# A decoder block on eight cores: modulation weights by column groups, keys and values behind them slice by slice

## The chip, the cores and the metric

The kernel runs on the 8 cores of one Trainium2 chip. The metric is the device time of the slowest core, in microseconds. Each core computes one block of 128 queries.

## What is computed

A hybrid decoder block on 1024 tokens of width 1024, in fp32. What matters here is its start:

```
mod = silu(c) @ w_ada + b_ada;  sh1, sc1, g1, sh2, sc2, g2 = split(mod, 6)
h = rmsnorm(x, norm1_w) * (1 + sc1) + sh1
cq, k, v, ki, wi, rq, rf, ri, rg, gates = split(h @ w_in)
cq = rmsnorm(cq);  q, qi = cq @ w_uq, cq @ w_uq_idx
score = sum over heads of relu(qi . ki) * wi;  attention over the 256 best keys, with a bias by distance
```

A gated linear recurrence runs on rq, rf, ri; both branches are gated, projected and followed by a SwiGLU layer.

## The kernel before

Each core holds x rotated so that its own tokens are tile 7 of 8, and computes h, keys, values, index keys and the recurrence's inputs for all tokens, the rest for its own 128. A product in fp32 quality is made of three matmuls (`product`, L866): each operand is rounded by ScalarE (`split_hi`, L436), the rest is taken by VectorE or GpSimd (`split_lo`, L445), and hi·hi, hi·lo, lo·hi are summed.

The order on each engine is written out by hand, as one program per engine, with semaphores between them. Weights are loaded in chunks by SyncE's queue alone (L467 to L509). A chunk goes to a slot and its load waits for the slot's former tenant to be used; rounded pieces go to a ring of four places and wait likewise (`before`).

The stage that the change touches: ScalarE squares the eight tiles of x (L645), VectorE scales them (L1259), TensorE turns them with transposes (L883 to L890), ScalarE copies them to `h_raw` (L652). VectorE sums silu(c) times the eight row blocks of the first 2048 modulation columns (L1262 to L1269) into `acc_e`, TensorE sums over partitions by 16 products with ones (L896), VectorE adds the bias and gain (L1271) and modulates h by slices of 128 features (L1283). ScalarE rounds each slice (L663); the rests of slices 3 and 6 are GpSimd's (L540), the others VectorE's (L1280). TensorE then makes the first projection (cq, wi, index keys; L902 to L913), then keys and values (L927), between them four products that reverse the bias rows (L922) and the up-projections of cq (L955, L960), whose inputs are prepared beside keys and values. Then come the index logits (L964), their sum on VectorE (L1336), the lower bound's softmax (L1305, L1339) and the 32-step search for the threshold (`search`, L1353). VectorE's queue has the wait for the lower bound's load (L1304) ahead of the rest of the index queries (L1309), for which the logits wait.

## Time and profile before

| | us |
|---|---|
| median of 3 runs (lowest, highest) | 525.98 (524.24, 526.71) |
| the profiled execution, span of its slowest core | 531.7 |
| spans of its cores | 527.5 to 531.7 |
| busy: TensorE, VectorE, ScalarE, GpSimd | 434.1, 377.6, 253.3, 220.7 |

The times are of runs without the profiler. Of the profiled execution the page gives the span alone, from first to last instruction of a core; no other time stands beside it.

### The profile page before, as it was taken

Reading aid. Unit: us, or ns where it says so; the run is one execution under the profiler, and the core shown is the slowest. Engines: PE = TensorE matmul, PEld = TensorE weight load, DVE = VectorE, ACT = ScalarE, POOL = GpSimd, SP = SyncE. Lnnn points to the kernel's source line nnn. Section 1 sums busy time; section 2 is a strip of 40 time slices with the busy share of each in tenths; the row PEclk is TensorE's granted clock in tenths of the full one; section 3 lists DMA queues with packets and bytes.
Section 4 is the critical chain, followed back from the end, with each engine's and each line's share of the span. In section 5 each row is a group of like instructions: output and inputs, shape, how many; then the busy total and the mean of one; then the engine's idle time right before and its main releaser. Section 6 shows DMA issues by size and latency. Waiting matters only on the chain.

```text
span 531.7 us, 5284 instructions; the slowest of 8 cores (527.5 to 531.7 us)
## 1 busy us (share of the span) xinstructions
PE 434.1 (82%) x1973; PEld 349.7 (66%) x1973; DVE 377.6 (71%) x439; ACT 253.3 (48%) x330; POOL 220.7 (42%) x116
## 2 busy tenths in 40 slices
PE   1308669999997999618999895979679899999994
PEld 0308547887885888416656784868458788888883
DVE  0493971258999999997899657473883696865665
ACT  2903542238017200852646485534723658666662
POOL 1001471112148799730798175530901243533340
PEclk9966689999997999877999897979968788888887
DMA  8999722040175621933540589512509299889961
GB/s 253 340 279 303 218 79 80 0 158 1 64 236 174 238 80 52 286 137 112 206 158 1 178 254 316 202 41 86 203 30 317 111 305 330 270 289 294 339 234 39
DMA packets 23539, 96.95 MB, mean 182 GB/s; under 512 B 1893, under 2 KB 5080, under 8 KB 17370
## 3 DMA queue, kind: packets, MB, share of 16 engines
q1 hardware_dynamic: 23514, 96.62, 56.0%
q8 instruction: 15, 0.25, 0.2%
q14 instruction: 10, 0.08, 0.0%
HBM read 96.08 MB, written 0.54 MB: 182 GB/s over the span
## 4 chain that ended last, share of the span: by engine, by line
PE 42%; DVE 36%; issue 8%; ACT 7%; DMA 5%; POOL 1%; SPq 1%; DVEq 0%; ACTq 0%; POOLq 0%
PE pp L868 10%; PE pp L870 10%; PE pp L869 10%; DVE region L1355 8%; DVE ss L1358 6%; DVE rounded L451 4%; DVE region L1326 3%; PE pp L1121 3%; PE pp L1129 2%; DMA region<-in_w_ffn_down 2%; DMA region<-in_w_ada 2%; DVE region L1269 2%; PE pp L1063 2%; DVE rounded L1280 2%; DVE region L1283 1%
## 5 line engine op out<-in xcount | busy, mean ns | idle before, releaser
L868 PE MATMUL pp<-rounded,rounded 128*128 128x512 f32 (+3 forms) x420 | 179.1, 430 | 35.3 <-DVE rounded L451 13.9
L451 POOL TENSOR_TENSOR rounded<-region,rounded 128x1024 fp32r<-128x1024 f32 (+2 forms) x39 | 97.0, 2496 | 185.9 <-ACT rounded L443 185.9
L869 PE MATMUL pp<-rounded,rounded 128*128 128x512 f32 (+3 forms) x420 | 171.1, 410 | 0.0
L870 PE MATMUL pp<-rounded,rounded 128*128 128x512 f32 (+3 forms) x420 | 171.0, 410 | 0.0
L443 ACT ACTIVATE rounded<-region 128x1024 fp32r<-128x1024 f32 (+2 forms) x124 | 119.8, 1016 | 84.2 <-DMA region<-in_w_in 47.6
L451 DVE TENSOR_TENSOR rounded<-region,rounded 128x1024 fp32r<-128x1024 f32 (+1 forms) x85 | 126.6, 1530 | 27.5 <-ACT rounded L443 27.3
L868 PEld LDWEIGHTS pp<-rounded,rounded 128*128 128x128 f32 (+1 forms) x420 | 86.4, 207 | 63.8 <-issue 29.5
L869 PEld LDWEIGHTS pp<-rounded,rounded 128*128 128x128 f32 (+1 forms) x420 | 86.9, 207 | 17.6 <-issue 2.2
L870 PEld LDWEIGHTS pp<-rounded,rounded 128*128 128x128 f32 (+1 forms) x420 | 86.3, 206 | 17.4
L546 POOL TENSOR_TENSOR region<-region 128x2048 f32<-128x2048 f32 x9 | 41.0, 4556 | 47.8 <-ACT region L704 34.5
L863 PE MATMUL pp<-ident,region 128*128 128x128 f32 x114 | 19.5, 335 | 29.9 <-issue 13.8
L1355 DVE TENSOR_SCALAR_CACHE_REDUCE region<-region,ss 128x1024 bf16<-128x1024 f32 x32 | 40.9, 1278 | 0.9
L863 PEld LDWEIGHTS pp<-ident,region 128*128 128x128 f32 x114 | 17.1, 176 | 33.8 <-issue 14.6
L1358 DVE SCALAR_TENSOR_TENSOR ss<-ss 128x1 int32<-128x1 int32 x31 | 29.6, 956 | 1.1
L704 ACT ACTIVATE region<-region,c_act 128x2048 f32<-128x2048 f32 x9 | 18.0, 1998 | 23.3 <-DMA region<-in_w_ada 23.3
L1121 PE MATMUL pp<-region 128*128 128x128 f32 x128 | 19.6, 317 | 10.5 <-DVE region L1451 10.5
L1121 PEld LDWEIGHTS pp<-region 128*128 128x128 f32 x128 | 18.2, 226 | 13.1 <-DVE region L1451 12.7
L1269 DVE SCALAR_TENSOR_TENSOR region<-region,c_act 128x2048 f32<-128x2048 f32 x7 | 16.5, 2355 | 3.1 <-DMA region<-in_w_ada 2.6
L590 POOL TENSOR_TENSOR region<-region 128x256 f32<-128x256 f32 x7 | 8.6, 1226 | 23.9 <-DVE region L1395 23.9
L758 ACT ACTIVATE region<-region,cmask 128x1024 f32<-128x1024 f32 x8 | 9.2, 1148 | 19.2 <-DVE cmask L1460 19.1
L1129 PE MATMUL pp<-region 128*64 128x128 f32 x128 | 16.2, 284 | 0.9 <-DVE region L1467 0.9
L1467 DVE COPY region<-pp 128x512 f32<-128x512 f32 x8 | 5.5, 692 | 15.8 <-PE pp L1121 15.8
(216 smaller groups left out, 509.2 us busy)
## 6 DMA issues: line engine op xcount, KB each, us to landing
region<-in_w_ada SPq DMA_DIRECT2D x24, 1024.0 KB, 8.9
region<-in_w_in SPq DMA_DIRECT2D x17, 1024.0 KB, 6.3
region<-in_w_gate_up SPq DMA_DIRECT2D x16, 1024.0 KB, 7.6
region<-in_w_ffn_down SPq DMA_DIRECT2D x11, 1024.0 KB, 10.9
region<-in_w_gate_up SPq DMA_DIRECT2D x8, 768.0 KB, 5.9
region<-in_x SPq DMA_DIRECT2D x9, 512.0 KB, 6.8
region<-in_w_out SPq DMA_DIRECT2D x4, 1024.0 KB, 14.8
region<-in_w_branch_rec SPq DMA_DIRECT2D x2, 1024.0 KB, 8.8
```

The costliest lines, as they stand in the source:

```text
L443: act.activation(p["hi"], p["raw"], ACT.Copy).then_inc(hi_ready, 1)
L451: engine.tensor_tensor(p["lo"], p["raw"], p["hi"].bitcast(F32), ALU.subtract).then_inc(lo_dve if name == "dve" else lo_pool, 1)
L546: pool.tensor_tensor(acc, acc, chunks[("ada2", 2 * k + part)]["dst"][:, 0, :], ALU.add).then_inc(ada_pool, 1)
L863: last = pe.transpose(dst[:, c * P:(c + 1) * P], a, ident[:, :])
L868: pe.matmul(out, ah, bh, start=start, stop=False)
L869: pe.matmul(out, ah, bl, start=False, stop=False)
L870: return pe.matmul(out, al, bh, start=False, stop=stop)
L1121: last = pe.matmul(bank[4 + x][:, c * P:(c + 1) * P], wide[h % 2][:, (4 * x + c) * P:(4 * x + c + 1) * P], diag[h % 2], start=True, stop=True)
L1129: last = pe.matmul(bank[7][HD * g:HD * (g + 1), r * P:(r + 1) * P], v_tok[:, c, HD * g:HD * (g + 1)], pT[h % 2][:, c, :], start=c == 0, st ...
L1269: dve.scalar_tensor_tensor(acc_e, c["dst"][:, 0, :], c_act[:, k:k + 1], acc_e, ALU.mult, ALU.add).then_inc(ada_summed, 1)
L1355: link(dve.tensor_scalar(chosen[r % 2], score, bound.bitcast(F32), None, ALU.is_ge, ALU.add, accum_out=count))
L1358: link(dve.scalar_tensor_tensor(bound, bound, 1 << (30 - r), drop, ALU.bitwise_xor, ALU.bitwise_xor))
```

## The change

The first 2048 modulation columns come in four groups, each of 256 columns of shift and 256 of scale, in two chunks of four row blocks. VectorE sums group by group (`modulation_rows`), TensorE makes four products with ones for a group (`modulation`), VectorE modulates two slices of h (`modulated`). The first projection and keys and values come in pairs of slices behind each group, with own slots (F, K) and a ring of four places; the modulation of group g + 1 stands ahead of the products of group g. GpSimd takes the rests of slices 0, 2, 4 and 6. x is not scaled: TensorE multiplies each tile with a diagonal of 1/rms, and half of the squares go to VectorE. The reversal of the bias is replaced by two DMAs through DRAM that skew the rows. The norm of cq and the up-projections come after keys and values. The up-projection's weights lie where x was; the lower bound's load waits for their use. The diff, cut:

```
+PAIR = 2 * (W_FIRST + 2 * P)
+GROUPS = KD // 2
...
-    brow, flip, vrows, cqn = at(O_VV + 1024, 384)[0:NH, :], at(O_VV + 1536, P), at(O_VV + 1664, P), at(O_VV + 1792, LORA)
-    acc_e, acc_l = at(O_ACC, 2 * D), at(O_ACC, 4 * D)
+    x_diag, sq_junk = at(O_VV + 3072, NT, P), at(O_ACC, D)
+    brow, vrows, cqn = at(O_VV + 1024, 384)[0:NH, :], at(O_VV + 1664, P), at(O_VV + 1792, LORA)
+    acc_e = [at(O_ACC + HALF * i, 2, 2 * P) for i in range(2)]
+    acc_l = at(O_ACC, 4 * D)
...
+    offsets["X"] = O_X + 5120
+    for i in range(3):
+        offsets[f"F{i}"], offsets[f"K{i}"] = O_ADA + PAIR * i, O_ADA + PAIR * i + 2 * W_FIRST
+    signals = {"F0": "B0", "F1": "B1", "F2": "B2", "K0": "B3", "K1": "B4", "K2": "B5"}
...
+    PAIR_RING = [O_ACC + D, O_ACC + D + 2 * W_FIRST, O_ACC + D + PAIR, O_ACC + D + PAIR + 2 * W_FIRST]
...
-    for k in range(KD):
-        chunk(("ada1", k), f"A{k % 4}", (1, 2 * D), rows_of(w_ada, k, 1, 0, 2 * D), summed=(ada_summed, k + 1))
...
+    for g in range(GROUPS):
+        for half in range(2):
+            src = w_ada[half * HALF:(half + 1) * HALF, 0:2 * D].rearrange("(k p) (two c) -> p k two c", p=P, two=2)
+            chunk(("ada1", 2 * g + half), ("R0", "R1", "A2", "A3")[(2 * g + half) % 4], (4, 2, 2 * P), [src[:, :, two, g * 2 * P:(g + 1) * 2 * P] for two in range(2)],
+                  summed=(ada_summed, 2 * g + half + 1))
+        chunk(("first", g), f"F{g % 3}", (2, W_FIRST), rows_of(T["w_first"], 2 * g, 2, 0, W_FIRST), [2 * W_FIRST], PAIR_RING, ("pool",))
+        chunk(("kv", g), f"K{g % 3}", (2, 2 * P), rows_of(w_in, 2 * g, 2, C_K, 2 * P), [4 * P], PAIR_RING, ("pool",))
+    tenant["A0"] = tenant["A1"] = (ring_used, 2 * GROUPS)
+    for o in FIRST_RING:
+        split_tenant[o] = None
+    chunk("uq", "X", (4, 512), T["w_both_uq"].rearrange("(k p) c -> p k c", p=P), [SLOT])
...
-    H_LO_POOL = (3, 6)
+    H_LO_POOL = (0, 2, 4, 6)
+    H_LO_PLACE = {2: 0, 4: 2, 6: 4, 7: 6}
...
+                if name == ("ada2", 4):
+                    sp.wait_ge(brow_stored, 16)
+                    sp.dma_start(bass.AP(skew_d.tensor, 0, [[P * 513, NH], [513, P], [1, 384]]), bias_d.rearrange("h (o j) -> h o j", o=1).broadcast_to([NH, P, 384])).then_inc(brow_stored, 16)
+                if name == ("ada2", 8):
+                    sp.wait_ge(brow_stored, 32)
+                    sp.dma_start(bias8[:, :, :], bass.AP(skew_d.tensor, P - 1, [[512, P], [P * 513, NH], [1, 256]])).then_inc(bias_loaded, 16)
                 if c["before"]:
                     reader, value = c["before"]
                     sp.wait_ge(reader, value)
-                sp.dma_start(c["dst"], c["src"]).then_inc(slot_full[c["slot"]], 16)
+                if isinstance(c["src"], list):
+                    for two in range(2):
+                        sp.dma_start(c["dst"][:, :, two, :], c["src"][two]).then_inc(slot_full[c["slot"]], 16)
+                else:
+                    sp.dma_start(c["dst"], c["src"]).then_inc(slot_full[c["slot"]], 16)
...
-        sp.dma_start(rb_sb[:, :], T["rel_bias"]).then_inc(const_loaded, 16)
-        sp.dma_start(bk_sb, T["bucket_steps"]).then_inc(const_loaded, 16)
+        sp.dma_start(rb_sb[:, :], T["rel_bias"]).then_inc(vec_loaded, 16)
+        sp.dma_start(bk_sb, T["bucket_steps"]).then_inc(vec_loaded, 16)
         load_x(range(3, NT))
-        load(*[("ada1", k) for k in range(5)])
+        load(("ada1", 0), ("ada1", 1), ("first", 0), ("kv", 0), ("ada1", 2), ("ada1", 3), ("first", 1), ("kv", 1))
         sp.dma_start(valid[:, :], T["tile_valid"]).then_inc(valid_loaded, 16)
         sp.wait_ge(brow_ready, 1)
         sp.dma_start(bias_d, brow).then_inc(brow_stored, 16)
-        load(("ada1", 5), ("ada1", 6), ("ada1", 7), ("first", 0), ("first", 1), "kv", "uq")
+        load(("ada1", 4), ("ada1", 5), ("ada1", 6), ("ada1", 7), ("first", 2), ("kv", 2), ("first", 3), ("kv", 3))
+        sp.wait_ge(tr_full, 16)
+        load("uq")
         sp.dma_start(mask_wide.bitcast(I32), T["level_masks"].rearrange("p (u t) -> p u t", u=8)).then_inc(mask_loaded, 16)
-        sp.wait_ge(brow_stored, 16)
-        sp.dma_start(bias_rev, bass.AP(bias_d.tensor, 0, [[1, P], [384, NH], [1, 256]])).then_inc(bias_loaded, 16)
-        sp.wait_ge(tr_full, 16)
+        load(("rf", 0))
+        sp.wait_ge(ring_used, used("uq"))
         sp.dma_start(lbr, T["lb_logits"].rearrange("(o l) c -> o l c", o=1).broadcast_to([P, 2, RW])).then_inc(lb_loaded, 16)
-        load(("rf", 0), ("rf", 1), *[("ada2", n) for n in (0, 1, 2, 3, 4)], ("ri", 0), *[("ada2", n) for n in (5, 6, 7)], ("ri", 1),
+        load(("rf", 1), *[("ada2", n) for n in (0, 1, 2, 3, 4)], ("ri", 0), *[("ada2", n) for n in (5, 6, 7)], ("ri", 1),
              ("ada2", 8), ("ada2", 10))
...
-        for e in range(4):
-            split_lo(pool, "pool", e)
...
+        for e in range(2 * GROUPS):
+            if e in H_LO_PLACE:
+                k = H_LO_PLACE[e]
                 pool.wait_ge(h_hi_ready, k + 1)
                 pool.tensor_tensor(h_lo[:, k, :], h_raw[:, k, :], h_hi[:, k, :].bitcast(F32), ALU.subtract).then_inc(h_lo_pool, 1)
+            split_lo(pool, "pool", e)
...
-        for t in range(NT):
-            act.wait_ge(x_loaded[t // 2], 32)
...
+        for hf in range(2):
+            for t in (4 * hf, 4 * hf + 2):
+                act.wait_ge(x_loaded[t // 2], 32)
+                act.activation(junk, x_tok[:, t, :], ACT.Square, accum_out=ss[:, t:t + 1]).then_inc(sq_act, 1)
+                act.wait_ge(sq_act, t // 2 + 1)
+            act.wait_ge(mean_ready, hf + 1)
+            act.activation(rstd[:, 8 + 4 * hf:12 + 4 * hf], ss[:, 8 + 4 * hf:12 + 4 * hf], ACT.Sqrt).then_inc(root_ready, 1)
         for g in range(16):
             hf, k = divmod(g, KD)
             act.wait_ge(tr_full, g + 1)
             act.activation(h_raw[:, k, hf * HALF:(hf + 1) * HALF], bank[g % 4], ACT.Copy).then_inc(turned, 1)
-        act.wait_ge(ada_summed, KD)
-        def bias_copy(j):
...
+            if g in (11, 14):
+                split_hi(act, (g - 11) // 3)
+        for k in range(KD):
+            act.wait_ge(h_ready, k + 1)
+            act.activation(h_hi[:, k, :], h_raw[:, k, :], ACT.Copy).then_inc(h_hi_ready, 1)
+            if k < 2 * GROUPS - 2:
+                split_hi(act, k + 2)
+        act.wait_ge(ring_used, used(("kv", GROUPS - 1)))
         act.activation(cqn, bank[6][:, 0:LORA], ACT.Square, accum_out=ss[:, 16:17]).then_inc(cqsq_done, 1)
         act.wait_ge(mean_ready, 3)
         act.activation(rstd[:, 16:17], ss[:, 17:18], ACT.Sqrt).then_inc(root_ready, 1)
         act.activation(cqn, bank[6][:, 0:LORA], ACT.Copy, scale=rstd[:, 17:18]).then_inc(cqn_ready, 1)
...
         for g in range(16):
             hf, k = divmod(g, KD)
-            pe.wait_ge(xn_ready, 4 * hf + 4)
-            if g == 8:
-                pe.wait_ge(ada_summed, KD - 2)
+            pe.wait_ge(x_diag_ready, 4 * hf + 4)
             if g >= 4:
                 pe.wait_ge(turned, g - 3)
-            turn4(bank[g % 4], [x_tok[:, 4 * hf + t, k * P:(k + 1) * P] for t in range(4)]).then_inc(tr_full, 1)
+            for t in range(4):
+                last = pe.matmul(bank[g % 4][:, t * P:(t + 1) * P], x_tok[:, 4 * hf + t, k * P:(k + 1) * P], x_diag[:, 4 * hf + t, :], start=True, stop=True)
+            last.then_inc(tr_full, 1)
         pe.wait_ge(consts_ready, 1)
...
+        def modulation(g):
+            pe.wait_ge(ada_summed, 2 * g + 2)
+            for two in range(2):
+                for q in range(2):
+                    i = 2 * g + q + KD * two
+                    last = pe.matmul(bank[7][:, i:i + 1], acc_e[g % 2][:, two, q * P:(q + 1) * P], ones[:, 0:1], start=True, stop=True)
+            last.then_inc(cols_full, 1)
+        modulation(0)
+        for g in range(GROUPS):
+            if g + 1 < GROUPS:
+                modulation(g + 1)
+            for q in range(2):
+                k = 2 * g + q
+                hi, lo = use(2 * g, 2, W_FIRST)
+                pe.wait_ge(h_lo_pool if k in H_LO_POOL else h_lo_dve, H_LO_RANK[k])
+                first, end = k == 0, k == KD - 1
+                split = LORA + NIH
+                product(bank[6][:, 0:split], h_hi[:, k, own], h_lo[:, k, own], hi[:, q, 0:split], lo[:, q, 0:split], first, end)
+                for hf in range(2):
+                    cols = slice(hf * HALF, (hf + 1) * HALF)
+                    last = product(bank[4 + hf], hi[:, q, split:], lo[:, q, split:], h_hi[:, k, cols], h_lo[:, k, cols], first, end)
+                if q:
+                    last.then_inc(ring_used, 1)
+                hi, lo = use(2 * g + 1, 2, 2 * P)
+                if k == 0:
+                    pe.wait_ge(turned, 16)
                 for part in range(2):
                     c = slice(part * P, (part + 1) * P)
                     for hf in range(2):
                         cols = slice(hf * HALF, (hf + 1) * HALF)
-                        last = product(bank[2 * part + hf], hi[:, k % 4, c], lo[:, k % 4, c], h_hi[:, k, cols], h_lo[:, k, cols], k == 0, k == KD - 1)
-                if k % 4 == 3:
+                        last = product(bank[2 * part + hf], hi[:, q, c], lo[:, q, c], h_hi[:, k, cols], h_lo[:, k, cols], first, end)
+                if q:
                     last.then_inc(ring_used, 1)
-        for k in range(3):
-            keys_values((k,))
...
         pe.wait_ge(cqn_ready, 1)
         pe.wait_ge(wi_ready, 1)
-        pe.wait_ge(bias_ready, 4)
+        pe.wait_ge(mod_ready, GROUPS)
         for k in range(2):
             last = pe.transpose(bank[7][:, k * P:(k + 1) * P], cqn[:, k * P:(k + 1) * P], ident[:, :])
         last.then_inc(cqt_full, 1)
...
         for hf in range(2):
-            dve.wait_ge(act_step, 4 * hf + 4)
+            for t in (4 * hf + 1, 4 * hf + 3):
+                dve.wait_ge(x_loaded[t // 2], 32)
+                if t > 1:
+                    dve.wait_ge(sq_dve, t // 2)
+                dve.tensor_tensor_reduce(out=sq_junk, in0=x_tok[:, t, :], in1=x_tok[:, t, :], scale=1.0, scalar=0.0, op0=ALU.mult, op1=ALU.add,
+                                         accum_out=ss[:, t:t + 1]).then_inc(sq_dve, 1)
+            dve.wait_ge(sq_dve, 2 * hf + 2)
+            dve.wait_ge(sq_act, 2 * hf + 2)
             dve.tensor_scalar(ss[:, 8 + 4 * hf:12 + 4 * hf], ss[:, 4 * hf:4 * hf + 4], 1.0 / D, EPS, ALU.mult, ALU.add).then_inc(mean_ready, 1)
             dve.wait_ge(root_ready, hf + 1)
             dve.reciprocal(rstd[:, 4 * hf:4 * hf + 4], rstd[:, 8 + 4 * hf:12 + 4 * hf]).then_inc(rstd_ready, 1)
             dve.wait_ge(rstd_ready, hf + 1)
+            dve.wait_ge(ident_ready, 1)
             for t in range(4 * hf, 4 * hf + 4):
-                dve.tensor_scalar(x_tok[:, t, :], x_tok[:, t, :], rstd[:, t:t + 1], None, ALU.mult).then_inc(xn_ready, 1)
-        dve.wait_ge(cact_ready, 1)
...
+                dve.tensor_scalar(x_diag[:, t, :], ident[:, :], rstd[:, t:t + 1], None, ALU.mult).then_inc(x_diag_ready, 1)
+        link(dve.tensor_scalar(vcol[:, V_BADA + KD:V_BADA + 2 * KD], vcol[:, V_BADA + KD:V_BADA + 2 * KD], 1.0, None, ALU.add))
...
+        def modulation_rows(g, half):
+            c = chunks[("ada1", 2 * g + half)]
+            dve.wait_ge(slot_full[c["slot"]], c["full"])
+            for i in range(4):
+                k = 4 * half + i
+                if k == 0:
+                    if g >= 2:
+                        dve.wait_ge(cols_full, g - 1)
+                    link(dve.tensor_scalar(acc_e[g % 2], c["dst"][:, i, :, :], c_act[:, k:k + 1], None, ALU.mult))
+                else:
+                    ins = dve.scalar_tensor_tensor(acc_e[g % 2], c["dst"][:, i, :, :], c_act[:, k:k + 1], acc_e[g % 2], ALU.mult, ALU.add)
+                    if i == 3:
+                        ins.then_inc(ada_summed, 1)
+                        dve.wait_ge(ada_summed, 2 * g + half + 1)
+                    else:
+                        link(ins)
+        def modulated(g):
+            dve.wait_ge(cols_full, g + 1)
+            pair = slice(2 * g, 2 * g + 2)
+            dve.tensor_tensor(mod[:, pair], bank[7][:, pair], vcol[:, V_BADA + 2 * g:V_BADA + 2 * g + 2], ALU.add)
+            link(dve.tensor_tensor(mod[:, KD + 2 * g:KD + 2 * g + 2], bank[7][:, KD + 2 * g:KD + 2 * g + 2], vcol[:, V_BADA + KD + 2 * g:V_BADA + KD + 2 * g + 2], ALU.add))
+            dve.tensor_tensor(mod[:, KD + 2 * g:KD + 2 * g + 2], mod[:, KD + 2 * g:KD + 2 * g + 2], vcol[:, V_N1 + 2 * g:V_N1 + 2 * g + 2], ALU.mult).then_inc(mod_ready, 1)
+            dve.wait_ge(mod_ready, g + 1)
+            for k in (2 * g, 2 * g + 1):
+                dve.wait_ge(turned, KD + k + 1)
+                dve.tensor_scalar(h_raw[:, k, :], h_raw[:, k, :], mod[:, 8 + k:9 + k], mod[:, k:k + 1], ALU.mult, ALU.add).then_inc(h_ready, 1)
+        dve.wait_ge(cact_ready, 1)
+        for g in range(GROUPS):
+            modulation_rows(g, 0)
+            if g:
+                h_rest(2 * g - 2)
+                h_rest(2 * g - 1)
+            modulation_rows(g, 1)
+            modulated(g)
+        h_rest(KD - 2)
         h_rest(KD - 1)
-        dve.wait_ge(mask_loaded, 16)
-        dve.tensor_copy(lvl_mask[:, :, :], mask_wide.bitcast(I32)).then_inc(mask_ready, 1)
         dve.wait_ge(cqsq_done, 1)
...
+        dve.wait_ge(mask_loaded, 16)
+        dve.tensor_copy(lvl_mask[:, :, :], mask_wide.bitcast(I32)).then_inc(mask_ready, 1)
...
-        dve.wait_ge(bias_ready, 4)
+        dve.wait_ge(bias_loaded, 16)
```

## Rows read from the trace of the kernel before

**Rows 1.** Spans and granted clocks of the cores

```profile
core 0: 531.7 us, clock 0.871
```

**Rows 2.** The chain of waits in order of time: start us, us, what

```profile
136.93 1.30 DVE region L1355 x2
```

**Rows 3.** Stretches: busy us per engine (instructions), granted clock, DMA share, GB/s

```profile
52.00:54.00 2.00, 1.48 (x7) 1.39 (x7) 0.41 (x3) 0.00 (x0) 0.00 (x0) 0.50 1.01 291
...
60.00:62.00 2.00, 2.00 (x7) 1.29 (x7) 2.00 (x3) 0.62 (x1) 0.00 (x0) 0.59 0.87 162
...
76.00:78.00 2.00, 1.50 (x5) 1.41 (x6) 1.00 (x1) 0.00 (x0) 2.00 (x2) 0.50 0.00 0
...
120.00:130.00 10.00, 10.00 (x44) 7.97 (x44) 7.68 (x8) 8.79 (x9) 0.35 (x1) 1.00 0.00 1
...
230.00:240.00 10.00, 0.00 (x0) 0.00 (x0) 9.69 (x13) 3.56 (x6) 1.36 (x2) 0.62 0.21 86
```

**Rows 4.** Timeline of TensorE: start us, us, instruction, idle before

```profile
47.23 6.25 PE L896 MATMUL pp<-ones,region 128*128 128x1 f32 x32 [1.23 <-DVE region L1269]
...
76.50 0.59 PE L868 MATMUL pp<-rounded,rounded 128*128 128x264 f32 x1 [3.66 <-POOL rounded L451]
...
100.14 1.95 PE L955 MATMUL pp<-region 128*128 128x128 f32 x16
...
111.97 0.50 PE L868 MATMUL pp<-rounded,rounded 64*128 64x512 f32 x1
...
327.73 3.75 PE L1121 MATMUL pp<-region 128*128 128x128 f32 x16 [6.55 <-DVE region L1451]
...
334.89 2.05 PE L1121 MATMUL pp<-region 128*128 128x128 f32 x16
```

**Rows 5.** Timeline of ScalarE

```profile
14.15 1.06 ACT L645 ACTIVATE region<-region 128x1024 f32<-128x1024 f32 x1
...
15.33 1.06 ACT L645 ACTIVATE region<-region 128x1024 f32<-128x1024 f32 x1
...
82.86 0.38 ACT L668 ACTIVATE region<-pp 128x256 f32<-128x256 f32 x1 [8.45 <-PE pp L870]
```

**Rows 6.** Timeline of VectorE

```profile
18.50 2.74 DVE L1259 TENSOR_SCALAR region<-region,rstd 128x1024 f32<-128x1024 f32 x4
...
37.72 2.35 DVE L1269 SCALAR_TENSOR_TENSOR region<-region,c_act 128x2048 f32<-128x2048 f32 x1 [0.33 <-DMA region<-in_w_ada]
...
60.55 0.80 DVE L1283 TENSOR_SCALAR region<-region,mod 128x1024 f32<-128x1024 f32 x1
...
61.27 1.21 DVE L1280 TENSOR_TENSOR rounded<-region,rounded 128x1024 fp32r<-128x1024 f32 x1
...
62.41 3.61 DVE L1283 TENSOR_SCALAR region<-region,mod 128x1024 f32<-128x1024 f32 x2
...
84.99 1.29 DVE L1299 TENSOR_TENSOR rounded<-pp,rounded 128x512 fp32r<-128x512 f32 x2 [0.32 <-ACT rounded L674]
...
98.12 0.69 DVE L1305 TENSOR_TENSOR region<-region 128x512 f32<-128x512 f32 x1
...
176.12 3.34 DVE L1326 SCALAR_TENSOR_TENSOR region<-region,c_act 128x2048 f32<-128x2048 f32 x1
```

**Rows 7.** Timeline of GpSimd

```profile
34.03 0.93 POOL L532 TENSOR_SCALAR penalty<-valid 128x8 f32<-128x8 f32 x1 [31.11 <-DMA valid<-in_tile_valid]
...
49.34 1.84 POOL L451 TENSOR_TENSOR rounded<-region,rounded 128x784 fp32r<-128x784 f32 x1 [14.05 <-ACT rounded L443]
...
62.52 2.94 POOL L540 TENSOR_TENSOR rounded<-region,rounded 128x1024 fp32r<-128x1024 f32 x1 [2.98 <-ACT rounded L663]
...
103.74 4.76 POOL L451 TENSOR_TENSOR rounded<-region,rounded 128x1024 fp32r<-128x1024 f32 x2 [22.19 <-ACT rounded L443]
...
176.03 1.29 POOL L565 TENSOR_TENSOR region<-region 128x512 f32<-128x512 f32 x1
```

**Rows 8.** DMA issues from 44 to 70 us: size, us from issue to landing

```profile
region<-in_w_in SPq DMA_DIRECT2D x1, 1024.0 KB, 5.1
```

103 lines of the change are left out of this document (14 added, 89 removed).

## The prediction

> **What bounds the kernel now.** I read the spans of the cores first, then the chain of waits in order of time, then the table of stretches, and last the timelines engine by engine up to 137 us. The slowest core spans 531.7 us [rows 1]; the median of the runs is 525.98 us, 5.7 us less. The sum below is made against that span, and its difference is laid on the median. The chain goes through VectorE: at 136.93 us the 32-step search for the top 256 scores begins [rows 2], and VectorE is busy for 9.69 us of the ten from 230 to 240 us, with TensorE at rest [rows 3]. So whatever moves the start of the search moves the end. What starts the search are the index logits on TensorE, which begin at 111.97 us [rows 4]; between the two lie 25.0 us that the change leaves as they are. The question is thus when the index logits can start.
>
> **x turned by a diagonal.** Today four squares on ScalarE, 1.18 us apart [rows 5], stand ahead of each half, and four scalings of 2.74 us follow (18.50 to 21.24 us) [rows 6]. Two squares of four go to VectorE, which is free: 2.4 us less. The scalings become four diagonals of 128x128, for which I estimate 0.7 us together (0.6 by VectorE's smallest operations, 1.4 if each took half of 512 columns' 0.69): 2.0 us less. Turning starts at 16.8 us in place of 21.2. But a transpose becomes a true fp32 product, two records each. The same form, a wide tile as weights and a diagonal moving, takes 2.05 us for eight at full clock and 3.75 us at half clock [rows 4]; the eight products with the up-projection take 1.95 us [rows 4]. I take 0.24 us each: 64 are 15.4 us, plus 1.7 us for a start at half clock. Turning ends at 33.9 us. The modulation's products for the first group, four at half of 6.25/16 us [rows 4] since the clock is up, end it at 34.8 us. VectorE has summed group 0 long before (its 2 MB land by about 25 us) and waits there.
>
> **The first modulation weights by groups.** VectorE's sums go from 2048 columns at 2.35 us to 512 columns, 0.69 us by another operation of that width [rows 6], 0.72 with its semaphore. A group has eight, the first cheaper: 5.4 us. With two scalings of h (0.75 each, start to start), one rest (1.2) [rows 6] and the small operations (0.6, estimated from those around 53.5 us), VectorE has 8.7 us of its own for each group. GpSimd has one rest of h (2.38, as two of 1024 columns take 4.76), the rest of a first piece (1.84) and that of a keys-and-values piece of 512 columns (1.29) [rows 7]: 5.5 us. These do not overlap. At 176.03 us GpSimd starts an operation, and VectorE's accumulating sum of 2048 columns, issued at 176.12, takes 3.34 us in place of 2.35; the two scalings of h at 62.41 us take 3.61 us in place of 1.5 beside GpSimd's 2.94 [rows 6, 7]. Waiting in turn, each VectorE operation lets one GpSimd operation by. The Trainium skill, "SBUF — State Buffer", on the engine side of its ports, calls this an exclusive lock of a whole instruction; if the pair were shared by rate instead, the 8.6 us below would be some 4. By that rule, the trace agrees.
>
> First cycle, from 34.8 us: GpSimd waits for tile_valid, which lies behind 9.8 MB in the queue (x 4.2, four chunks 4.2, two pairs 1.3) and should land about 35.5 us (34.0 now [rows 7]), so all its work falls into it: 1.84 + 1.28 + 2.38 + 1.84 + 1.28 = 8.6 us, on top of VectorE's 8.7: group 1 is summed at 52.1 us. TensorE must do its four modulation products before the products of group 0, at half clock since it has idled: 1.6 us, 53.7 us.
>
> Second cycle. The splitting ring has four places, so ScalarE's split of the third pair waits for TensorE's use of the first. A product of 512 columns is 10/44 = 0.227 us [rows 3]; a slice of k costs 1.71 us for the first projection and 2.73 us for keys and values. Two and one of them, 6.2 us, and 1.6 us for a start at half clock (a wait of 3.66 us was followed by a granted clock of 0.50, which is 1.2 GHz [rows 3, 4]) free the place at 61.5 us. In line behind it: the split, 0.85 by its 784 columns, and the rounding of h, 1.06 for 1024 as for the squares [rows 5]; VectorE's rest 1.2 after 0.8 more of GpSimd, GpSimd's 1.28, four sums 2.9: 69.6 us, so 15.9 us a cycle. Modulation again 1.6: 71.2 us. The third cycle is the same without GpSimd's 1.28 (it stands behind the last h): 14.6 + 1.6, so 87.4 us. Then TensorE has slices 4 to 7 before it, 4 x 4.44 = 17.8 us and 1.6 us at half clock. Keys and values end at 106.8 us; they now end at about 110, one up-projection of 1.95 us before the index logits. The 3.4 us of turning the bias (four products) are in what is removed, and so are its copies on ScalarE; I count no more for them.
>
> **What stood beside keys and values and now stands behind them.** The norm of cq ran while TensorE went on with keys and values. Now it is bare. ScalarE's square to VectorE's last rest of the index keys took 82.86 to 86.28 us, 3.4 us [rows 5, 6]; cqT 0.7 follows: +4.2. The two up-projections take 1.95 us each at full clock [rows 4] and twice that at half; after mostly idle time I take 5.3 us: +9.5. The lower bound's load now waits in SP's queue for the second one. One load of 1 MB on an empty queue landed after 5.1 us [rows 8]; half of it, at the 291 GB/s of another stretch [rows 3], comes to 3.3 us: +12.8. VectorE stands at that wait, and behind it are three operations of 0.69 us and the rest of the index queries, 0.69 us, for which the index logits wait: +15.6, so 122.4 us in place of 111.97, 10.4 us later. TensorE has idled 6 us by then: the first logits and the turning of v run at half clock, 1.7 us more. The mask's cast (2.3 us) fits under the up-projections and the load. The search starts 12.1 us later.
>
> **DMA.** The first weights move in pieces of 1 KB. At 291 GB/s (52 to 54 us, keys and values, pieces of this size [rows 3]) every chunk lands before its reader. The worst stretch at this piece size is the bias rows, 162 GB/s [rows 3], all read from one place of 12 KB. At that rate group 1 lands at 48 us (needed 49), groups 2 and 3 near 65 and 82 (needed 66 and 83): 0 to 2 us, I take 0 as the nearer row is that of w_in. The Trainium skill, "DMA: Bandwidth & Descriptors", Specifications, holds 512 B enough for the full rate; by that the term is 0 too, by the bias row 2. The skewed bias (1.6 MB out, 1 MB back) goes between second modulation loads during the search, when the queue waits for free slots, and its reader comes after the search: 0, and with that cover gone 5 to 8 us. VectorE's first group of sums hides under the turning: 0, else 5.
>
> **Sum.** Start of turning -4.4, longer turning and everything to the end of keys and values: together 110 to 106.8, -3.2; the bare tail from there, 15.6 against some 1.8, +13.8; half clock +1.7; rounding leaves +12.1. The span would be 543.8 us, and the median 525.98 + 12.1 = 538 us.
>
> **Rivals.** (a) *The pipeline is bound by TensorE* (chance 0.12): neither the port nor the ring holds VectorE up. Then 34.8 + 8.7 + 0.8 = 44.3 us, four groups of 8.9 us and three modulations of 0.8 end at 82.3 us, and the time is 513.6 us. For it: TensorE's work is short. Against it: the blocked rows and the queue order. It decides once keys and values end before 94.7 us. (b) *The port costs nothing but the ring does* (0.15): the cycles are 7.8 + 1.9 + 1.2 + 2.9 = 13.8 us and 1.6, the first starts at 45.1; keys and values end at 95.2 us, 526.5 us, no change. For it: GpSimd could fall into ScalarE's and TensorE's turns. (c) *Turning stays at half clock* (0.06): 64 x 0.48 = 30.8 us, 13.7 us more than counted, 552 us; against it the clock rose after one such group of eight. (d) The tail alone is off by 4 us either way, or the search meets GpSimd otherwise; this is in my own case (0.67): 530 to 547 us.
>
> **Numbers.** What this kernel's measurement can tell from no change is 0.5%, 2.6 us. Slower by more: nearly all of my case, (c) and a third of (b), 0.75. Within: 0.11, most of (b). Faster: (a) and the low end of (b), 0.14. The range leaves out (a), and (c) but for its low end: 524 to 548 us.
>
> **What would show it.** Right: turning from about 17 to 34 us; cols_full after it; VectorE's scalar_tensor_tensor rows of 512 columns spread over 2 us and more each where GpSimd works; first products of group 0 near 54 us, four bursts of TensorE with gaps of 4 to 7 us between three of them; keys and values ending near 107; SP issuing the lower bound near 116; index logits near 122; search near 149. Wrong: keys and values ended by 95 us, or index logits less than 8 us after them.

## The result: 38 us slower, 26 us more than forecast

| | before | after |
|---|---|---|
| median, 4 runs each (lowest, highest) | 526.35 (524.24, 528.18) | 564.32 (562.71, 566.63) |
| profiled span of the slowest core | 531.7 [rows 1] | 560.6 |
| first step of the search, median of 8 cores | 135.2 | 153.3 |
| first to last of its 32 steps, median of 8 cores | 92.9 | 113.2 |

The ratio is 1.073, 95% interval [1.069, 1.078]. The forecast was 538 us, its range 524 to 548: the sign was right, the size not.

Read the two spans with care. The page's row of the granted clock, in tenths by 40 slices of the span, before:

```profile
PEclk9966689999997999877999897979968788888887
```

and after:

```profile
PEclk9995877985999757998889999978996999999999
```

In the last quarter TensorE, which bounds that stage, mostly had 8 tenths before and 9 after: the span before is 6 us over the median of its kernel, the one after 4 us under its own. So the spans differ by 29 us where the medians differ by 38. What can be compared is the front of the trace, up to the end of the search, where VectorE sets the pace. The last two rows of the table are the first and last start of the search's operation, taken from each of the 8 cores: +18.1 us to its start, +20.3 us inside it, together 38.4 us for 38.0 measured. Some chips granted lower clocks throughout, so the experiments are told as ratios to the kernel before on the same chip and by these two lengths.

**Inside the search.** The chain of waits in order of time (start us, us, what), slowest core:

```profile
161.95 8.03 DMA region<-in_w_ada
170.06 2.36 DVE region L1354
172.44 29.88 DMA region<-in_w_ada
202.41 2.35 DVE region L1354
```

Before, the search was a chain of VectorE alone. Now the second modulation's chunks are on it. SyncE's queue over the same time:

```profile
161.95 0.80 SPq L488 DMA_DIRECT2D region<-in_w_ada  x2
162.80 0.76 SPq L477 DMA_DIRECT2D bias_skewed<-bias_rows  x1
172.44 5.22 SPq L488 DMA_DIRECT2D region<-in_w_ada  x1
177.70 2.22 SPq L488 DMA_DIRECT2D region<-in_w_in  x1
```

The chunk issued at 172.44 us stands right behind the skewed write (1.5 MB, issued at 162.80 us) and lands 29.88 us later. The stretches (busy us of TensorE, its weight loads, VectorE, ScalarE, GpSimd; clock; DMA share; GB/s):

```profile
180.00:190.00 10.00, 5.50 (x25) 4.22 (x23) 3.28 (x1) 0.00 (x0) 5.62 (x2) 0.99 1.01 185
190.00:200.00 10.00, 0.00 (x0) 0.00 (x0) 0.00 (x0) 0.00 (x0) 0.00 (x0) 0.50 0.63 187
```

From 190 to 200 us no engine computes: VectorE, which before was busy for 9.5 us and more of every ten from 140 to 240 us (9.69 in the last of them [rows 3]), stands still until 202.41 us, and so does all that follows it.

**Ahead of the search.** Timelines of VectorE and of ScalarE (start us, us, instruction, idle before and what ended it):

```profile
44.19 8.40 DVE L1287 SCALAR_TENSOR_TENSOR region<-region,c_act 128x512 f32<-128x512 f32 x4
...
57.05 4.51 DVE L1287 SCALAR_TENSOR_TENSOR region<-region,c_act 128x512 f32<-128x512 f32 x3
```

```profile
63.61 0.86 ACT L458 ACTIVATE rounded<-region 128x784 fp32r<-128x784 f32 x1 [6.62 <-PE pp L885]
...
81.70 0.86 ACT L458 ACTIVATE rounded<-region 128x784 fp32r<-128x784 f32 x1 [5.77 <-PE pp L885]
```

Four rows of 512 columns took 2.1 us each, where they take 0.78 with GpSimd at rest; GpSimd worked without a pause from 41.35 to 52.0 us. Twice ScalarE waited some 6 us for a place in the ring. Both were forecast. TensorE from there on:

```profile
19.05 16.19 PE L903 MATMUL pp<-region 128*128 128x128 f32 x128 [5.78 <-DVE region L1267]
```

```profile
52.64 1.87 PE L916 MATMUL pp<-ones,region 128*128 128x1 f32 x8 [16.62 <-DVE region L1287]
...
88.70 1.87 PE L916 MATMUL pp<-ones,region 128*128 128x1 f32 x8 [4.29 <-DVE region L1287]
...
114.63 3.65 PE L957 MATMUL pp<-region 128*128 128x128 f32 x16 [1.76 <-DVE region L1327]
118.12 1.95 PE L961 MATMUL pp<-region 128*128 128x128 f32 x16
...
128.87 0.79 PE L883 MATMUL pp<-rounded,rounded 64*128 64x512 f32 x1 [8.81 <-DVE rounded L1337]
```

The last line is the first index logit, 16.9 us after its place before [rows 4]. The 8.81 us ahead of it are the lower bound's load, in the chain of waits:

```profile
120.10 6.08 DMA region<-in_lb_logits
126.20 0.70 DVE region L1333
```

### The profile page after: what moved, and what is told of

It is laid out like the page before. It is cut to its first block, busy times and chain, and to the rows that moved or that the text cites. A ratio compares the mean times of both kernels' runs of the same rounds, so it can differ in the third digit from the quotient of the medians.

```text
span 560.6 us, 5449 instructions; the slowest of 8 cores (552.9 to 560.6 us)
## 1 busy us (share of the span) xinstructions
PE 425.4 (76%) x2029; PEld 342.1 (61%) x2029; DVE 398.4 (71%) x480; ACT 247.2 (44%) x320; POOL 225.6 (40%) x118
## 4 chain that ended last, share of the span: by engine, by line
DVE 38%; PE 30%; DMA 13%; ACT 6%; issue 6%; SPq 5%; POOL 1%; DVEq 0%; ACTq 0%; POOLq 0%
DVE rounded L466 9%; PE pp L883 7%; DMA region<-in_w_ada 7%; PE pp L884 6%; PE pp L885 6%; DVE region L1383 5%; DVE ss L1386 5%; DMA region<-in_w_ffn_down 4%; SPq L486 3%; DVE region L1287 3%; PE pp L1122 3%; DVE region L1354 3%; ACT rounded L458 3%; PE pp L1130 2%; DMA region<-in_w_first 2%
## 5 line engine op out<-in xcount | busy, mean ns | idle before, releaser
L883 PE MATMUL pp<-rounded,rounded 128*128 128x512 f32 (+3 forms) x420 | 174.5, 420 | 60.5 <-ACT region L730 26.0
L466 POOL TENSOR_TENSOR rounded<-region,rounded 128x1024 fp32r<-128x1024 f32 (+3 forms) x41 | 98.3, 2407 | 188.3 <-ACT rounded L458 188.2
L884 PE MATMUL pp<-rounded,rounded 128*128 128x512 f32 (+3 forms) x420 | 167.0, 402 | 0.0
L885 PE MATMUL pp<-rounded,rounded 128*128 128x512 f32 (+3 forms) x420 | 166.4, 400 | 0.0
L466 DVE TENSOR_TENSOR rounded<-region,rounded 128x1024 fp32r<-128x1024 f32 (+1 forms) x85 | 133.7, 1622 | 15.9 <-ACT rounded L458 15.9
L883 PEld LDWEIGHTS pp<-rounded,rounded 128*128 128x128 f32 (+1 forms) x420 | 83.1, 200 | 89.5 <-POOL rounded L466 32.5
L884 PEld LDWEIGHTS pp<-rounded,rounded 128*128 128x128 f32 (+1 forms) x420 | 83.8, 200 | 16.2 <-issue 1.2
L885 PEld LDWEIGHTS pp<-rounded,rounded 128*128 128x128 f32 (+1 forms) x420 | 83.1, 199 | 17.3
L1287 DVE SCALAR_TENSOR_TENSOR region<-region,c_act 128x512 f32<-128x512 f32 x28 | 31.7, 1132 | 4.0 <-DMA region<-in_w_ada 3.1
L1122 PE MATMUL pp<-region 128*128 128x128 f32 x128 | 19.7, 317 | 10.2 <-DVE region L1479 10.2
L916 PE MATMUL pp<-ones,region 128*128 128x1 f32 x32 | 6.6, 326 | 26.2 <-DVE region L1287 26.2
L1122 PEld LDWEIGHTS pp<-region 128*128 128x128 f32 x128 | 18.2, 226 | 12.8 <-DVE region L1479 12.3
L916 PEld LDWEIGHTS pp<-ones,region 128*128 128x128 f32 x32 | 6.3, 294 | 27.2 <-DVE region L1287 27.2
L681 ACT ACTIVATE rounded<-region 128x1024 fp32r<-128x1024 f32 x8 | 8.3, 1050 | 30.1 <-DVE region L1303 30.1
L903 PE MATMUL pp<-region 128*128 128x128 f32 x128 | 16.2, 294 | 5.8 <-DVE region L1267 5.8
L903 PEld LDWEIGHTS pp<-region 128*128 128x128 f32 x128 | 16.0, 210 | 7.1 <-DVE region L1267 7.1
```

Of the source, the lines that this page charges most:

```text
L466: engine.tensor_tensor(p["lo"], p["raw"], p["hi"].bitcast(F32), ALU.subtract).then_inc(lo_dve if name == "dve" else lo_pool, 1)
L883: pe.matmul(out, ah, bh, start=start, stop=False)
L884: pe.matmul(out, ah, bl, start=False, stop=False)
L885: return pe.matmul(out, al, bh, start=False, stop=stop)
L903: last = pe.matmul(bank[g % 4][:, t * P:(t + 1) * P], x_tok[:, 4 * hf + t, k * P:(k + 1) * P], x_diag[:, 4 * hf + t, :], start=True, stop= ...
L1122: last = pe.matmul(bank[4 + x][:, c * P:(c + 1) * P], wide[h % 2][:, (4 * x + c) * P:(4 * x + c + 1) * P], diag[h % 2], start=True, stop=True)
```

## The experiments

Two theories: T1, the skewed write costs some 20 us where it stands in the queue; T2, the port, the ring and the bare tail make the 18 us ahead of the search. "Early" below is the first kernel, from which the others are made.

**1. The skewed write at another place.** `skew_early`:

```
                 if name == ("ada2", 4):
-                    sp.wait_ge(brow_stored, 16)
-                    sp.dma_start(bass.AP(skew_d.tensor, 0, ...), ...).then_inc(brow_stored, 16)
...
         load(("rf", 0))
+        sp.wait_ge(brow_stored, 16)
+        sp.dma_start(bass.AP(skew_d.tensor, 0, ...), ...).then_inc(brow_stored, 16)
         sp.wait_ge(ring_used, used("uq"))
```

> The changed kernel with its skewed write (1.5 MB out of the 12 KB of bias rows) issued right after the loads of the first weights, where SP's queue then waits for the query weights' place and the DMA engines are at rest. Theory T1 (in the changed kernel the loads of the second modulation weights stand behind this write, and the search phase, where every engine was at rest from 190 to 200 us, pays some 20 us for that): the idle time of 19 us ahead of VectorE's second modulation sums goes away, and the time falls by 18 to 21 us, to 543 to 546 us. Rival R1 (the loads were late for another reason, such as waiting for free slots or the two weight streams sharing the engines; the write itself costs the 5 to 8 us of the prediction): 556 to 560 us. Rival R2 (the write lengthens whatever stands beside it, and here the query weights' load comes behind it): the search starts later than 157 us by up to 10 us, and the time stays over 550 us.

Measured: 544.84 us, ratio 1.036 [1.033, 1.039]; the search takes 92.9 us again, its start stays (155.0 us; 153.3 in the changed kernel, on another chip). 19.5 us hang on the place of one DMA: T1 holds. The write itself is slow here too: it is issued at 67.74 us, the DMA engines fall quiet at about 98 us, and from 80 to 90 us it is alone on them:

```profile
80.00:85.00 5.00, 3.99 (x18) 2.89 (x16) 1.80 (x1) 2.44 (x3) 1.89 (x1) 1.00 0.53 69
85.00:90.00 5.00, 1.72 (x8) 1.72 (x9) 3.12 (x5) 0.00 (x0) 0.00 (x0) 0.71 0.53 61
```

At 61 to 69 GB/s and half of the DMA engines' time, 1.5 MB need over 20 us; nobody waits for them at this place.

**2. Why the write is slow.** First the order of its dimensions, at the old place (`skew_16`, cut to the destination; the source turns in the same way):

```
-  [[P * 513, NH], [513, P], [1, 384]]
+  [[513, P], [P * 513, NH], [1, 384]]
```

> The changed kernel with the skewed write at its old place in the queue, and only the order of its dimensions turned: 128 rows outermost, the 8 heads within, the same bytes to the same addresses. If the write was long because its outermost dimension of 8 spread it over only 8 of 16 queues' engines (T1a), it takes half as long, the second modulation's chunk behind it lands some 10 us earlier, and the time is 552 to 556 us. If it was long for what its rows are (1,536 bytes at a pitch of 2,052, out of one place of 12 KB, T1b), the order changes nothing: 562 to 566 us.

Then extra transfers of 1.5 MB at the old place, in a kernel whose real write is early (cut; the wait ahead of the bias load counts one transfer more):

```
+                if name == ("ada2", 4):
+                    sp.dma_start(<destination>, <source>).then_inc(brow_stored, 16)
```

> The kernel of the run with the early skewed write (544.84 us), and at the old place of that write, ahead of the second modulation's fifth chunk, a second write of the same 12 KB of bias rows, 1,024 rows of 1,536 bytes, into a scratch area, at a pitch of 2,048 bytes in place of 2,052. It computes nothing more. If the skewed write is slow because its rows lie at a pitch that is not a multiple of anything wide (T1b-pitch), this one is cheap: 544 to 550 us. If it is slow because all 1,024 rows are read from one place of 12 KB (T1b-source), it costs as much as in the changed kernel: 560 to 565 us.

> As the run before in this list, but the extra write has the skewed pitch of 2,052 bytes and its 1,024 rows of 1,536 bytes are read one behind the other from 1.5 MB of another input, in place of from the 12 KB of bias rows. T1b-source: reads of one place were the price, so this one is cheap, 544 to 551 us. T1b-pitch: 560 to 565 us. If both runs come out near 552 to 556 us, the price is half of each, or that of any transfer of 1.5 MB from DRAM to DRAM at this place.

> The kernel of the run with the early skewed write, with an extra write of the same 1,024 rows of 1,536 bytes at the skewed pitch at the old place, now out of SBUF (the 8 rows of the bias row tile) in place of out of DRAM. Two earlier runs showed that neither the source of 12 KB nor the pitch is the price. Theory T1c (a transfer from DRAM to DRAM moves about 100 GB/s where one from DRAM to SBUF moves 300, whatever its rows): this one is cheap, and the time lies within 6 us of the kernel with the early write. Rival T1d (any write of 1.5 MB into DRAM costs this, wherever it comes from): 18 to 24 us over it.

> As the run before in this list, but from DRAM to DRAM, and the 1.5 MB lie in one piece on both sides (16 pieces of 96 KB) in place of in 1,024 rows of 1,536 bytes. T1c and T1d: 18 to 24 us over the kernel with the early write. Rival T1e (the short rows make it slow, DRAM to DRAM needs longer ones than DRAM to SBUF): within 8 us of it, since 1.5 MB at 300 GB/s are 5 us.

> The kernel of the run with the early skewed write, with an extra transfer of the same 1.5 MB from DRAM to DRAM at the old place: 192 rows of 8,192 bytes, laid down at a pitch of 8,196 bytes, so that the rows are apart and off any boundary as the skewed ones are, but five times as long. If the length of the rows makes the skewed write slow (T1e), this one is cheap, within 8 us of the kernel with the early write. If it is that the rows lie apart (the long extra transfer lay in one piece), it costs 18 us and more, as the rows of 1,536 bytes did.

> The kernel with the early skewed write and an extra write of 1,024 rows of 1,536 bytes at the old place, read one behind the other from 1.5 MB of another input and laid down at a pitch of 2,048 bytes: both properties of the skewed write are taken away, only the short rows lie apart. Measured by the length of the 32-step search on the median core (93 us without an extra write; 113 with the skewed write there; 103 with only the pitch changed, 104 with only the source changed). If source and pitch are two prices that add, the search takes 94 to 97 us. If either only relieves the same bottleneck, 100 to 104 us.

The times are 565.74, 568.74, 570.86, 551.14, 557.92 and 555.38 us in this order (the last a single run), on chips where the kernel before takes 533 to 538, not 525 as on the chip of the first experiment. The expectations had been set on that first chip's times, and read so the first two runs seemed to clear both properties of the rows, as the third expectation says; the lengths of the search say otherwise. Measured by the length of the search, median of 8 cores (lowest, highest), over the 92.9 us of the kernel with the early write:

```
what stands at the old place                            search us              over
nothing (skew_early)                                     92.9 (91.7,  94.7)      0
as in the change: 1,536 B, one 12 KB source, odd pitch  113.2 (111.8, 114.9)   +20.3
  out of 8 rows of SBUF (extra_sbuf)                    113.5 (111.9, 115.4)   +20.6
  128 rows outermost (skew_16)                          107.3 (103.4, 110.3)   +14.4
  source spread over 1.5 MB (extra_cold)                104.4 (97.7, 107.3)    +11.5
  pitch 2,048 B (extra_aligned)                         102.6 (101.9, 106.1)    +9.7
  both (extra_both)                                      99.2 (94.4, 101.8)     +6.3
8,192 B rows, odd pitch, spread source (extra_8k)        98.4 (92.8, 101.3)     +5.5
one piece (extra_long)                                   96.1 (92.9,  98.6)     +3.2
```

My first guess, 8 engines in place of 16, explains 6 of 20 us at most: the order changed the time of the kernel little (562.17 us, 1.071 [1.066, 1.077], where 552 to 556 was expected). With 128 rows outermost the DMA engines are mostly busy (shares of 0.57 to 1.09), but they move some 90 GB/s (32 to 150), the loads issued at 172.69 us and after included:

```profile
172.00:174.00 2.00, 2.00 (x11) 1.65 (x10) 1.97 (x4) 0.00 (x0) 0.00 (x0) 1.00 1.09 62
174.00:176.00 2.00, 2.00 (x10) 1.69 (x9) 1.82 (x7) 0.00 (x0) 0.00 (x0) 1.00 0.57 32
176.00:178.00 2.00, 2.00 (x10) 1.65 (x9) 1.89 (x5) 1.30 (x1) 0.00 (x0) 1.00 1.03 150
178.00:180.00 2.00, 2.00 (x11) 1.65 (x10) 1.93 (x4) 0.71 (x1) 1.22 (x1) 1.00 1.03 116
180.00:182.00 2.00, 2.00 (x11) 1.65 (x10) 2.00 (x1) 0.00 (x0) 2.00 (x1) 1.00 0.91 84
182.00:184.00 2.00, 2.00 (x11) 1.65 (x10) 1.41 (x1) 0.00 (x0) 2.00 (x2) 1.00 1.06 102
```

The Trainium skill, "DMA: Bandwidth & Descriptors", section "Why a DMA increments its semaphore by 16 and not by 1", says that the outermost sizes decide how many engines share a DMA. By that the write has 8 engines here and 16 in `skew_16`; the DMA share of 0.53 in the first experiment agrees with 8. The small gain of the order says that the number of engines was not the main bound.

Both properties of the rows carry a price: the one place from which all 1,024 are read, and the pitch of 2,052 bytes. Each alone, taken away, about halves the cost, and both together take it to 6 us. They do not add: they would come to 19.4 us, and 14.0 is what goes, on the median core of the one run of both (its longest search is 101.8 us, its shortest 94.4). The same page of the Trainium skill, section "How a descriptor splits into AXI transactions", has a descriptor that does not start on a 256-byte boundary begin with an access from the boundary below. Of my bets in this group, that the pitch or the source alone would be found cheap and that the SBUF source would be fell; for both together the 99.2 us lie between the 94 to 97 of two prices that add and the 100 to 104 of one bottleneck. What the memory does with such rows stays open: the runs show the prices, not the mechanism. Nor do they show what the length of the rows counts by itself. With odd pitch and spread source, rows of 8,192 bytes cost 5.5 us where rows of 1,536 cost 11.5, but `extra_8k` and `extra_long` have an outermost dimension of 16, all the other extra writes one of 8, and in `skew_16` the order alone was worth 5.9 us. No run had short rows, a spread source and 16 or more outermost.

**3. The lower bound's load without its wait.** `lb_free`, made from early:

```
-    offsets["X"] = O_X + 5120
+    offsets["X"] = O_X + 2048
...
         load("uq")
+        sp.dma_start(lbr, T["lb_logits"]...).then_inc(lb_loaded, 16)
...
-        sp.wait_ge(ring_used, used("uq"))
-        sp.dma_start(lbr, T["lb_logits"]...).then_inc(lb_loaded, 16)
```

> The kernel of the run with the early skewed write, and the query weights loaded into another place, so that the lower bound's load no longer waits for the second up-projection. Theory T2 (the bare tail holds this load: issued at 120.1 us, landed 6.1 us later, VectorE's four operations behind it, index logits at 128.9 us): the index logits start 5 to 7 us earlier, at 122 to 124 us, and the time falls by 5 to 7 us against the early skewed write, to about 538 us. Rival (the up-projection's copies and the rests hold the logits as well, so the load is hidden behind them once it is gone): less than 3 us.

Measured: 533.81 us, 1.015 [1.011, 1.019], 11 us off; the search starts at 143.3 us in place of 155.0. Twice what I expected: the idle time of TensorE ahead of the logits (8.81 us in the changed kernel, 8.83 in early) goes whole, since the logits now start on the heels of the up-projection, and with it the half clock behind it (the turning of v, eight matmuls, took 1.90 us there and takes 1.0 here).

**4. Two slices of keys and values held back.** `hold_kv`, made from `lb_free`; slice 6 before the turning of cq, slice 7 behind it:

```
-        act.wait_ge(ring_used, used(("kv", GROUPS - 1)))
+        act.wait_ge(ring_used, used(("first", GROUPS - 1)))
...
+        keys_values(KD - 2)
         ...
         last.then_inc(cqt_full, 1)
+        keys_values(KD - 1)
```

> The kernel of the run before in this list, and two of the eight slices of keys and values held back on TensorE: slice 6 stands before the turning of cq, slice 7 behind it, so that the norm of cq is covered as it was in the kernel before. Theory (the norm's 3.4 us and cqT's 0.7 us were bare): the norm of cq hides behind 2.7 us of products, and the time falls by 2 to 4 us against the run before it. Rival (after the change VectorE is behind in the norm as well because the copies of keys and values then compete with it): 0 us, within 1 us of it.

Measured: 527.24 us, 1.003 [1.000, 1.006]; search start 137.6 us, 5.7 earlier. More than expected again for the same reason: besides the norm, the first up-projection loses the half clock (3.60 us in `lb_free`); both now take 1.79 us.

```profile
110.74 1.79 PE pp L963 x16
112.53 1.79 PE pp L967 x16
```

**5. GpSimd's rests taken away.** `pool_memset`, made from early:

```
-                pool.tensor_tensor(h_lo[:, k, :], h_raw[:, k, :], h_hi[:, k, :].bitcast(F32), ALU.subtract).then_inc(h_lo_pool, 1)
-            split_lo(pool, "pool", e)
+                pool.memset(h_lo[:, k, :].bitcast(F32), 0.0).then_inc(h_lo_pool, 1)
+            p = pieces[e]
+            pool.wait_ge(hi_ready, p["order"])
+            pool.memset(p["lo"].bitcast(F32), 0.0).then_inc(lo_pool, 1)
```

> The kernel of the run with the early skewed write, with GpSimd's four rests of h and its eight rests of the first and keys-and-values pieces left out: each is a write of zeros of the same size, which reads nothing. Theory T2 (VectorE's rows of 512 columns stand at 2.1 us and more because GpSimd's operations, which read two tiles, take turns with them): the rows fall to 0.7 to 0.8 us throughout, group 1 is summed near 45 us in place of 52.6, and with the ring of four places still in force the time falls by 9 to 13 us, to 532 to 536 us. Rival (VectorE's turn is hidden behind TensorE and the ring): 0 to 3 us, over 541 us.

Measured: 1.021 [1.013, 1.028] against 1.036, 8 us off where 9 to 13 was expected (545.94 us on a chip where the kernel before takes 534.66); search start 146.7 us, 8.3 earlier. VectorE and GpSimd in the first cycle:

```profile
39.21 2.32 DVE L1288 SCALAR_TENSOR_TENSOR region<-region,c_act 128x512 f32<-128x512 f32 x3
42.71 3.11 DVE L1288 SCALAR_TENSOR_TENSOR region<-region,c_act 128x512 f32<-128x512 f32 x4
```

```profile
39.32 1.22 POOL L564 MEMSET rounded<- 128x784 f32 x2
40.47 0.95 POOL L561 MEMSET rounded<- 128x1024 f32 x1
41.37 1.22 POOL L564 MEMSET rounded<- 128x784 f32 x2
```

The first three rows stand beside GpSimd's writes of zeros and take 0.78 us each; the four behind them, 3.11 us in place of 8.40, run when GpSimd is done. The ring's waits are still there:

```profile
56.16 0.86 ACT L458 ACTIVATE rounded<-region 128x784 fp32r<-128x784 f32 x1 [5.95 <-PE pp L886]
```

So the rows were long because of GpSimd's subtracts, which read two tiles, and not because GpSimd was at work at all. Most of the gain is in the first cycle; later the ring holds VectorE back anyway.

**6. Eight places in the ring, then no GpSimd at all.** `ring_8_hold` is `hold_kv` with

```
+    PAIR_RING = [o + x for o in (O_ACC + D, O_ACC + D + PAIR, O_SG, O_VV + 2560) for x in (0, 2 * W_FIRST)]
```

> The kernel with two slices of keys and values held back (527.24 us), with eight places in the splitting ring in place of four. Theory (ScalarE's splits of the third and fourth pairs wait 6.6 and 5.8 us for TensorE, and VectorE's and GpSimd's rests wait behind them; without that wait a cycle is VectorE's 8.7 us and the 5 to 6 us that GpSimd takes from it): 2 to 6 us off, to 521 to 525 us. Rival (the cycles are bound by VectorE and GpSimd taking turns alone, the ring's wait lies beside it): within 1 us of 527. Rival (the ring was the bound alone): 10 us off and more, to 517 us or less.

Measured: 0.997 [0.992, 1.002]; search start 132.1 us, 5.5 earlier. `dve_rests` moves all early rests to VectorE (cut; GpSimd's own loop over them is taken out):

```
-[2 * W_FIRST], PAIR_RING, ("pool",))
+[2 * W_FIRST], PAIR_RING, ("dve",))
...
-    H_LO_POOL = (0, 2, 4, 6)
+    H_LO_POOL = ()
...
             modulation_rows(g, 1)
+            for e in (2 * g, 2 * g + 1):
+                split_lo(dve, "dve", e)
             modulated(g)
```

> The kernel with two slices of keys and values held back and eight places in the splitting ring (0.997 of the kernel before), with GpSimd's four rests of h and its eight rests of the first pieces moved to VectorE, so that GpSimd is at rest up to the search. Theory (GpSimd's 1.84 to 2.8 us operations each cost VectorE their whole length, where VectorE does the same in 0.7 to 1.2 us): a cycle falls from 17.5, 16.5 and 14.1 us to 12 to 13 us, the keys and values end some 9 us earlier, and the time is 0.98 of the kernel before, give or take 0.005. Rival (VectorE has more work of its own and the DMA chunks set the cycle): within 2 us of the kernel it is made from.

Measured: 0.983 [0.969, 0.997]; search start 122.2 us, 9.9 earlier. Last, `dve_order` loads the third pair ahead of two modulation chunks:

```
-load(("ada1", 4), ("ada1", 5), ("ada1", 6), ("ada1", 7), ("first", 2), ("kv", 2), ...
+load(("ada1", 4), ("ada1", 5), ("first", 2), ("kv", 2), ("ada1", 6), ("ada1", 7), ...
```

> The kernel with all early rests on VectorE (0.983 of the kernel before), with the third pair of first and keys-and-values weights loaded ahead of the modulation's seventh and eighth chunk: ScalarE's split of it waited 4.18 us for its landing, and VectorE's rest of h waited 2.39 us behind that. Expected: a cycle of 14.2 us becomes one of 12, 1 to 2.5 us off, 0.978 to 0.982 of the kernel before; rival: the chunks behind it land later by the same, no change.

Measured: 518.82 us, 0.972 [0.967, 0.977], search start 118.0 us, 4.2 earlier, and so somewhat more than expected: this version beats both kernels. Its cycles take 12 us, and VectorE pauses for under 1 us in each:

```profile
42.14 3.11 DVE L1287 SCALAR_TENSOR_TENSOR region<-region,c_act 128x512 f32<-128x512 f32 x4
45.28 1.58 DVE L466 TENSOR_TENSOR rounded<-region,rounded 128x784 fp32r<-128x784 f32 x2
47.20 0.16 DVE L1297 TENSOR_TENSOR mod<-pp,vcol 128x2 f32<-128x2 f32 x1 [0.34 <-PE pp L908]
...
54.27 3.11 DVE L1287 SCALAR_TENSOR_TENSOR region<-region,c_act 128x512 f32<-128x512 f32 x4
57.41 1.58 DVE L466 TENSOR_TENSOR rounded<-region,rounded 128x784 fp32r<-128x784 f32 x2
59.76 0.16 DVE L1297 TENSOR_TENSOR mod<-pp,vcol 128x2 f32<-128x2 f32 x1 [0.78 <-PE pp L908]
```

**7. The diagonal alone, in the kernel before.** `x_diag_alone`, cut; two squares of four go to VectorE as well, and TensorE no longer waits for the sums halfway through the turning:

```
-            turn4(bank[g % 4], [x_tok[:, 4 * hf + t, k * P:(k + 1) * P] for t in range(4)]).then_inc(tr_full, 1)
+            for t in range(4):
+                last = pe.matmul(bank[g % 4][:, t * P:(t + 1) * P], x_tok[:, 4 * hf + t, k * P:(k + 1) * P], x_diag[:, 4 * hf + t, :], start=True, stop=True)
+            last.then_inc(tr_full, 1)
```

> The kernel before with one part of the change alone: x turned by a product with a diagonal of the reciprocal norms, and two of four squares on VectorE; the modulation sums, keys and values and the bias stay as they were. The eight scalings on VectorE (5.5 us) go, eight small diagonals and four squares (about 4.5 us) come, and the sums of the first modulation weights, which set the start of the products at 54 us and end on the landing of their last chunk, start little earlier. Theory: the turning takes longer but ends well before the sums, so 0 us, within 2 us of the kernel before. Rival (the turning was the bound): 3 to 6 us slower. Rival (the sums start earlier and pull the rest): 2 to 4 us faster.

Measured: 0.995 [0.987, 1.003]; search start 135.8 us against 135.2. By itself it shows no effect.

## Why the prediction was wrong

The step that failed is in the part on DMA: "The skewed bias ... goes between second modulation loads during the search, when the queue waits for free slots, and its reader comes after the search: 0, and with that cover gone 5 to 8 us." I looked for the reader of the write and found none before the search's end. I did not ask who stands behind it in the queue: a chunk that VectorE needs within the search. The cover did not exist, and its price was wrong too, since I took 1.5 MB at the rate of loads into SBUF, while these rows cost 20.3 us. Even the row that the prediction read for a load out of the same 12 KB, 162 GB/s [rows 3], would have made 10 us of it. That is all of the excess but 6 us.

The other 6 us are terms of the sum, mis-sized. By steps:

- *Turning.* From 16.8 to 33.9 us; measured from 19.05 (two more DMAs now stand in the count that TensorE's first instructions wait for, and the constants are copied 1.9 us later) in 16.19 us, to 35.2. Right in kind, 1.3 us late. The first group's modulation products ended at 36.0, forecast 34.8. The wait for the first weights was hidden as forecast: VectorE stood for 3.10 us once, under the turning.
- *First cycle.* VectorE's 8.7 us and GpSimd's 8.6 on top: group 1 summed at 52.1, measured 52.6. The cycle took 16.5 us for 17.3, and with its later start the end came out nearly right, in part by luck: `tile_valid`, expected at 35.5 us, released GpSimd only at 40.58, and its work fitted into the cycle all the same. Sharing by rate would have given some 4.6 us less than 17.3, so the trace bears out the taking of turns, and experiment 5 shows that it is GpSimd's reads that cost.
- *The later cycles*, with the ring and the half clock: the third and fourth groups' modulation products ended at 73.5 and 90.6, forecast 71.2 and 87.4; cycles of 19.0 and 17.1 us for 17.5 and 16.2. Keys and values ended at 110.5, forecast 106.8: 3.7 us.
- *The bare tail.* The norm and cqT 4.1 us (4.1), the two up-projections 5.5 (5.3), VectorE behind the load 2.7 (2.8): right. The load itself 6.1 us, forecast 3.3: I had it alone on the queue at 291 GB/s, but 1 MB was issued 0.4 us behind it and shared the engines, which is the likely cause and was not tried.
- *Index logits* at 128.9 us, forecast 122.4; with half clock behind them (1.90 us for the turning of v), the search started at 157.2 on this core, forecast 149.0. That is 8 us late against the profiled core before, and 6 against the median of the cores.
- *The diagonal* and the removed bias products: forecast as no part of the difference beyond the start of turning; experiment 7 agrees for the diagonal, and no run tried the bias products alone.

Rivals (a) and (b) fell: there was a port price and a ring price. Where the experiments take both away, the cycle is 12 us and the time below that of the kernel before. No rival had the queue behind the skewed write, and the range ended 16 us under the result, because the one unknown with no row of its own had been given a price of 0 "with cover" and was not laid on top of the likeliest case.

What the change is worth without its costly details follows from the chain of experiments: 1.073, 1.036 (write early), 1.015 (load free), 1.003 (slices held), 0.997 (ring), 0.983 (rests on VectorE), 0.972 (order of loads). The last four intervals touch or overlap their neighbours', and they come from different chips; the search's start on the median core falls at each step from 1.036 on (155.0 to 118.0 us) and is the safer guide.

## What to carry over

A DMA that no one waits for is free only if nothing urgent stands behind it in its queue: for each DMA that is added, look up the next load in the order and its reader, not only the DMA's own reader. Price an unusual pattern (short rows, one source for all, odd pitch) apart from the rate of loads; where no row shows it, lay its upper bound on the likeliest case. When a pipeline of groups gives less than its work allows, look at what holds each buffer and which engines take turns: here moving work onto the busiest engine made it faster, as VectorE does in 1.2 us a rest of 1,024 columns that costs it some 2.4 us when GpSimd does it.
